# Rectifying and squaring one quad earlier, and row sums ahead of a residual addition, in an MLP of 7-product quads

**Profile.** One profiled execution on the slowest core, in us unless ns is written; L12 is line 12 of the kernel. 1 busy time (PEld: TensorE's weight loads), 2 busy tenths in 40 slices (PEclk: granted clock), 3 DMA queues, 4 the chain that ended last, 5 costly groups with the idle time before them and its releaser, 6 DMA issues.

```text
span 1572.8 us, 33537 instructions
## 1 busy us (share of the span) xinstructions
PE 1498.8 (95%) x13024; PEld 1417.5 (90%) x13024; DVE 1258.2 (80%) x2057; ACT 825.7 (52%) x1296; POOL 138.4 (9%) x142
## 2 busy tenths in 40 slices
PE   8999999998989899998999999999989998999988
PEld 8999999988989899898998888887889898998988
DVE  7866666669999999999836888888689999899833
ACT  6544444445644536455524777678555454363533
POOL 3000000001000000000242211211400000000041
PEclk9999999999999999999999999999999999999999
DMA  6233332222223232232235554454122222322311
GB/s 182 55 94 90 87 88 84 83 72 80 82 81 96 77 97 81 87 102 72 90 102 190 200 185 148 154 172 148 54 70 80 93 81 81 108 81 81 108 54 61
DMA packets 169554, 158.61 MB, mean 101 GB/s; under 512 B 5388, under 2 KB 160084, under 8 KB 169428
## 3 DMA queue, kind: packets, MB, share of 16 engines
q1 hardware_dynamic: 151346, 147.34, 29.8%
q10 hardware_dynamic: 18082, 9.48, 2.2%
HBM read 145.00 MB, written 11.80 MB: 100 GB/s over the span
## 4 chain that ended last, share of the span: by engine, by line
PE 71%; DVE 19%; issue 6%; ACT 3%; DMA 0%; SPq 0%; DVEq 0%; ACTq 0%
PE acc L2662 22%; PE acc L2988 9%; PE acc L3082 6%; PE pL L2988 5%; PE pM L2988 5%; PE pM L3140 3%; DVE S_all L1899 2%; DVE H_lo L1955 2%; DVE lo L1912 2%; DVE H_f L2089 2%; PE pO L2988 2%; DVE lo L1922 2%; ACT H_f L872 1%; PE acc L2923 1%; PE pL L2783 1%
## 5 line engine op out<-in xcount | busy, mean ns | idle before, releaser
L634 POOL TENSOR_TENSOR wlo<-wraw,whi 128x512 fp32r<-128x512 f32 x48 | 69.1, 1469 | 1181.2 <-ACT whi L729 1181.2
L798 ACT ACTIVATE hi<-wraw 128x1024 fp32r<-128x1024 f32 x60 | 63.4, 1057 | 123.0 <-PE acc L2988 122.9
L2662 PE MATMUL acc<-xa_hi,whi 128*128 128x288 f32 x544 | 124.9, 311 | 1.2 <-DVE hT L2159 1.2
L2662 PE MATMUL acc<-xa_hi,wlo 128*128 128x288 f32 x544 | 116.5, 296 | 0.0
L2662 PE MATMUL acc<-xa_lo,whi 128*128 128x288 f32 x544 | 116.0, 295 | 0.0
L2988 PE MATMUL acc<-X_lo,hi 128*128 128x288 f32 x384 | 113.7, 296 | 0.0
L2988 PE MATMUL acc<-X_hi,hi 128*128 128x288 f32 x384 | 113.6, 296 | 0.0
L2988 PE MATMUL acc<-X_hi,lo 128*128 128x288 f32 x384 | 113.3, 295 | 0.0
L2988 PE MATMUL acc<-H_hi,hi 128*128 128x288 f32 x336 | 101.4, 302 | 12.1 <-DVE H_lo L1955 10.8
L824 ACT ACTIVATE hi<-S_all 128x1024 fp32r<-128x1024 f32 x60 | 63.6, 1060 | 90.3 <-PE pL L2988 49.7
L2988 PE MATMUL acc<-H_hi,lo 128*128 128x288 f32 x336 | 101.0, 301 | 0.0
(11 more groups left out here) (535 smaller groups left out, 5012.0 us busy)
## 6 DMA issues: line engine op xcount, KB each, us to landing
wraw<-in_w_up_dram SPq DMA_DIRECT2D x64, 512.0 KB, 4.7
wraw<-in_w_down_dram SPq DMA_DIRECT2D x64, 512.0 KB, 4.5
Kp<-in_cache_k_dram SPq DMA_DIRECT2D x32, 512.0 KB, 4.2
Vp<-in_cache_v_dram SPq DMA_DIRECT2D x32, 512.0 KB, 5.4
wraw<-in_w_in_a_dram SPq DMA_DIRECT2D x30, 512.0 KB, 5.8
wraw<-in_w_kv_dram SPq DMA_DIRECT2D x16, 512.0 KB, 4.2
St<-in_state_hgrn_dram ACTq DMA_DIRECT2D x8, 512.0 KB, 6.3
out_dram<-Sn ACTq DMA_DIRECT2D x8, 512.0 KB, 4.8
```

Source lines behind the costliest of these rows:

```text
L634: ins = pool.tensor_tensor(wlo[s][:, k:k + 2, :], wraw[s][:, k:k + 2, :], whi[s][:, k:k + 2, :].bitcast(F32), ALU.subtract)
L798: act.activation(blocks4(hi02), by_rows(G % 2)[:, 0], ACT.Copy).then_inc(piece_hi, 1)
L2662: last = pe.matmul(acc[a][:, hf, 0:HALF], w[s][:, k, a * P:(a + 1) * P], x[k][:, hf * HALF:(hf + 1) * HALF], start=(k == 0 and n == 0), st ...
```

**Old kernel.**

| | us |
|---|---|
| median of 3 runs | 1574.53 (1574.26 to 1574.6) |
| the profiled execution: its time | 1574.6 |
| the profiled execution: its span | 1572.8 |
| TensorE (PE) busy | 1498.8 (95%) |
| VectorE (DVE) busy | 1258.2 (80%) |
| ScalarE (ACT) busy | 825.7 (52%) |
| chain that ended last: PE, DVE | 71%, 19% |

**Task.**

```python
def sq_relu_mlp(xn, w_up, w_down):          # w_up 1024 x 4096, w_down 4096 x 1024
    h = jax.nn.relu(xn @ w_up)
    return (h * h) @ w_down

# in run_trunk, once per layer
h = h + sq_relu_mlp(rmsnorm(h, g_mlp[l]), w_up[l], w_down[l])
```

**Patch.** On VectorE the rectifying of the up quad that stands just ahead of the four down quads moves from the second of these down quads to the first, right behind the addition that completes that up quad's blocks; its squaring on ScalarE moves with it, ahead of the high parts of the next quad's weights. In every down quad the row sums for the next quad's weights are made before the first residual addition instead of behind it.

```diff
@@ ScalarE, down_quad(G)
                 last_sums_high(G)
+                if is_up(G - 1):
+                    square_pair(G - 1)
                 if blocks is not None:
                     blocks(0)
                     blocks(1)
                 if nxt is None:
                     raw_high(G + 1)
-                if is_up(G - 2) and not is_up(G - 1) and place(G - 2) != (0, FCH - 1, 3):
-                    square_pair(G - 2)
-                if nxt is None:
                     sums_high(G + 1)
@@ VectorE, down_quad(G)
                 if is_up(G - 1):
                     add_second(G - 1)
+                    relu_pair(G - 1)
                 else:
                     h_part_6(G - 1)
                 last_sums_low(G)
+                if more:
+                    sum_rows(G + 1)
                 h_part_1(G)
                 if more:
-                    sum_rows(G + 1)
                     sum_three(G + 1)
                 h_part_2(G)
-                if is_up(G - 2) and not is_up(G - 1) and place(G - 2) != (0, FCH - 1, 3):
-                    relu_pair(G - 2)
                 if more:
                     sum_all(G + 1)
```

**Estimate beforehand.** The prediction took TensorE to set the pace in the down quads; waits of 4 x 1.3 + 0.1 = 5.3 us on top of 1574.5 gave 1579.8 us, between 1577 and 1583.5, with 0.82 on slower by over 0.2%.

**After the run.** Run time went up by 0.6%.

| | before | after |
|---|---|---|
| median, us | 1574.57 (1574.26 to 1575.46) | 1584.28 (1584.05 to 1584.55) |
| ratio | | 1.006 [1.0043, 1.0079] |
| profiled execution: time, span | 1574.6, 1572.8 | 1584.37, 1582.6 |
| PE, DVE, ACT busy, us | 1498.8, 1258.2, 825.7 | 1501.5, 1260.4, 827.0 |

The change makes the step 9.7 us slower. The engines have the same work as before; what grew is TensorE's waiting. TensorE's waits of the kernel after: engine, tile and line, what it waited for, us in total, times, longest.

A forecast was written before the change was run, and what follows sets the result against it.

The forecast's parts named there:

- TensorE sets the pace in the down quads: Runs of four down quads: the chain of waits stays on TensorE without a gap, so any wait there lengthens the end.
- The wait in each of four quads: Short-form down quads behind an up quad: first residual addition ends near 553.95, so TensorE waits about 1.3 us each.
- The first down quad of each MLP: Two long-form places, second and third products 4.98 us: the same shift just fits, costing 0 to 0.2 us.
- Rectifying and squaring taken out of the next quad are worth nothing: Quad after the first down quad: removing this VectorE and ScalarE work gains nothing, as TensorE waits for neither there.
- In the other down quads the row sums' 1.2 us nearly fit into the spare time: Other down quads: only the row sums move ahead, by 1.2 us, nearly covered by 1.36 us of spare time.
- At the end of the first MLP the order of VectorE's work alone changes and its sum does not: End of the first MLP, where VectorE is the slower engine: only its order of work changes; no time put down.

**Why the prediction had the direction right and the size too small.**

The main cause is shown: in four of the six down quads that follow an up quad, VectorE's first residual addition, which frees the bank of TensorE's fourth product, came behind 2.6 us of rectifying and row sums, and TensorE stood waiting 1.57 us. The stage around each of these places (four up quads and the first down quad behind them) grew from 73.4 to 75.2 us, 7.2 us in all. With all of the change kept but that addition put first in these quads, they took 73.4 us again and the kernel 1575.74 us, against 1574.43 before and 1584.28 with the change as it was made. Of the 4.5 us by which the forecast fell short, 2.0 lie in these four quads, 0.5 in the two at the head of each MLP and 2.5 at the end of the first MLP, less 0.5 us that the trace was ahead when the first MLP's down quads began.

- **TensorE sets the pace in the down quads, so a wait there goes to the end: right.** The 1.8 us of each place is found again in the total; nothing gave it back.
- **The wait in each of four quads, forecast 1.3 us: too small, 1.8 us.** This term of the sum was mis-sized. It set the durations of the work put ahead, 1.4 and 1.25 us, against 1.36 us of spare time. The addition came 2.79 us later instead of 2.65: the row sums started 1.33 us after the low parts that they wait for, where the next operation used to start after 1.13, and rectifying 0.78 us after the addition that it waits for, where the next used to start after 0.67; the overlap of the other operations gave part of this back. Left out were 0.14 us from the end of the residual addition to the start of the fourth product. And the 1.36 us were counted to the product's row in the chain, at 552.65, while its first matmul had begun at 552.49: 1.20 us were to spare. So TensorE waited 1.57 us, and its row behind the wait was 0.23 us longer (3.42 against 3.19).
- **The first down quad of each MLP, where TensorE's second and third products took 4.98 instead of 3.46 us, forecast 0 to 0.2 us each (0.1 for both in the sum): 0.3 us each.** Nearly right: the wait is 0.07 us, and the same 0.23 us behind it were left out.
- **Rectifying and squaring taken out of the next quad are worth nothing: right.** With the residual addition put first, both still left the second quad, and the four stages took 73.37 to 73.39 us against 73.39 to 73.41.
- **In the other down quads the row sums' 1.2 us nearly fit into the spare time: right where TensorE leads.** From the second to the third down quad of the second chunk it is 11.16 us in both kernels. In the last chunk of the first MLP it does not hold: TensorE waits 0.75 us there for the addition.
- **At the end of the first MLP the order of VectorE's work alone changes and its sum does not, so nothing was put down for it: this step failed.** That stage grew by 2.5 us. TensorE had time to spare there that the late additions used up, so that it was late in the last quad, where VectorE had to wait for it, and VectorE's next operation then fell otherwise beside one of GpSimd and took 1.59 us instead of 0.94. This costs 1.0 to 1.1 us: the old order in these quads alone brings the stage from 108.75 to 106.09 us, against 106.26 before. The other 1.5 us is a stretch of TensorE at the lower granted clock (1.2 of 2.4 GHz) at the start of the query panel. It did not come with the row sums moved alone, nor with the addition put first behind the up quads, which have the same order at the end of the MLP (107.34 and 107.27 us), so its cause is open. Without these 2.5 us the time would have been near 1581.8 us, inside the forecast range of 1577 to 1583.5; without the 1.5 us alone near 1582.8.

The two moves do not add up. The row sums moved alone cost 0.35 us in each of the four places, rectifying moved alone 0.49 us where the clock was full, both together 1.8: each alone about fits into the time that the addition had to spare, and the second finds nothing left.

**What to carry to other kernels.**

On an in-order engine, ask of each operation that is moved ahead what it now stands in front of, and when the result of that one is needed: here a 0.45 us addition had 1.2 us to spare, and 2.6 us were put before it. Work that frees a bank for the engine on the critical path goes first, and work whose result is wanted a quad later goes behind it. Count the wait at its full price, with the start behind a semaphore, the signal to the waiting engine and the row that runs slower after the wait; in a stage where one engine leads, check that the other's spare time isn't eaten before a place where the lead changes.

**What the runs showed of the hardware.**

- A VectorE operation that waits for the one just before it started 1.32 or 1.33 us after that one (row sums, L1898, behind low parts, L1916), and one that doesn't, 1.13 or 1.14 us (residual addition, L2139, behind L1916), for the same 1.22 us operation ahead. The Trainium skill, "VectorE: DVE Perf Modes", section "The DRAIN you can't avoid", tells of eight copies that took the same time with a semaphore after each as with one after the last; here, between other operations, the wait cost 0.19 us, and the measurement decides.
- Two VectorE operations at the end of the first MLP took longer while GpSimd's making of the query weights (L634) ran beside them: L1598, a sum for the norm, 1.84 us instead of 0.75, and L1519, the queries' low parts, 0.94 or 1.59 us instead of 0.81. The additions from a bank beside it (L2139, L2158) took 0.46 and 0.74 us, as elsewhere. The Trainium skill, "SBUF — State Buffer", section "SBUF: two separate sides", says that VectorE with two SBUF inputs and a GpSimd operation that reads SBUF exclude each other for a whole instruction; the trace agrees, in that the length of L1519 depends on where the operation fell.
- A wait can hide the lower clock: in the kernel with the old order at the end, one first down quad had second and third products of 4.97 us instead of 3.46, and its stage took 75.22 us, as at the full clock (75.21), since in either case the fourth product began some 0.14 us after VectorE's addition. Where only rectifying and squaring were moved, the same lower clock cost 1.0 us (74.90 against 73.89).
